# Weights loaded ahead of the key slots, every own-token product split in three, and the conditioning columns taken in pieces outside the weight ring

**Profile.** The page is one execution under the profiler, slowest core; times in us unless marked ns, Lnnn a source line. Parts: engine busy times, 40 slices in busy tenths (PEclk is TensorE's granted clock), DMA queues, the critical chain, the costliest instruction groups (busy, mean ns, idle before and its releaser), DMA issues.

```text
span 627.0 us, 11914 instructions; the slowest of 8 cores (603.6 to 627.0 us)
## 1 busy us (share of the span) xinstructions
PE 545.3 (87%) x5035; PEld 395.0 (63%) x5035; DVE 414.5 (66%) x864; ACT 268.4 (43%) x452; POOL 51.7 (8%) x89
## 2 busy tenths in 40 slices
PE   0185599998999999979999999999897888999895
PEld 0152399984455556445557777868675676787774
DVE  2432163314699999957789876489686669567775
ACT  2642622322431013214434654599256444555532
POOL 0001303002000103000010111300300000000000
PEclk9996598998999999969999999999899998999999
DMA  7969503019454378894646766737898487687840
GB/s 252 309 202 260 190 1 101 1 46 317 152 205 156 135 269 284 266 337 153 222 147 237 229 246 241 218 135 238 244 293 276 141 276 239 214 272 250 279 180 37
DMA packets 59426, 129.34 MB, mean 206 GB/s; under 512 B 3316, under 2 KB 6980, under 8 KB 59373
## 3 DMA queue, kind: packets, MB, share of 16 engines
q1 hardware_dynamic: 54589, 114.32, 55.1%
q0 software_dynamic: 4496, 14.06, 7.3%
q10 hardware_dynamic: 288, 0.20, 0.2%
HBM read 127.06 MB, written 1.51 MB: 205 GB/s over the span
## 4 chain that ended last, share of the span: by engine, by line
PE 67%; DMA 20%; ACT 5%; DVE 3%; issue 2%; POOL 2%; SPq 0%; ACTq 0%
PE ps L613 14%; DMA ring<-w 9%; PE ps L752 8%; PE ps L628 6%; PE ps L788 6%; PE ps L790 5%; PE ps L789 5%; DMA ring<-w_in 5%; PE ps L609 4%; PE ps L620 3%; PE ps L1119 2%; PE ps L941 2%; PE ps L672 2%; DMA ring<-w_ada 2%; DMA x<-x_keys 2%
## 5 line engine op out<-in xcount | busy, mean ns | idle before, releaser
L1257 ACT ACTIVATE hi<-ring 128x1024 fp32r<-128x1024 f32 x108 | 111.6, 1057 | 74.5 <-PE ps L790 74.1
L1779 DVE TENSOR_TENSOR ring_lo<-ring,hi 128x1024 fp32r<-128x1024 f32 x108 | 127.0, 1219 | 18.7 <-ACT hi L1257 14.6
L613 PE MATMUL ps<-ring,h_own 128*128 128x512 f32 x192 | 87.1, 608 | 0.0
L1760 DVE SCALAR_TENSOR_TENSOR conv<-apad,wdwT,conv 128x166 f32<-128x166 f32 x240 | 73.7, 384 | 0.0
L613 PEld LDWEIGHTS ps<-ring,h_own 128*128 128x128 f32 x192 | 36.5, 194 | 46.0 <-issue 45.9
L1717 DVE TENSOR_SCALAR_CACHE_REDUCE rel<-score,cand 128x1024 f32<-128x1024 f32 x31 | 39.7, 1279 | 1.1
L628 PE MATMUL ps<-ring,h_e 128*32 128x128 f32 x960 | 31.6, 287 | 6.3 <-DMA ring<-w_in 6.3
L788 PE MATMUL ps<-hi,t_hi 128*128 128x512 f32 x88 | 35.5, 404 | 1.7 <-DVE ring_lo L1779 1.5
L790 PE MATMUL ps<-ring_lo,t_hi 128*128 128x512 f32 x88 | 34.3, 390 | 0.0
L789 PE MATMUL ps<-hi,t_lo 128*128 128x512 f32 x88 | 34.3, 390 | 0.0
L628 PEld LDWEIGHTS ps<-ring,h_e 128*32 128x32 f32 x960 | 26.9, 115 | 11.7 <-DMA ring<-w_in 7.5
(11 more groups left out here) (424 smaller groups left out, 1024.7 us busy)
## 6 DMA issues: line engine op xcount, KB each, us to landing
ring<-w_in SPq DMA_DIRECT2D x17, 2048.0 KB, 12.6
ring<-w SPq DMA_DIRECT2D x16, 2048.0 KB, 10.3
ring<-w_ada SPq DMA_DIRECT2D x8, 2048.0 KB, 11.1
w_row<-w_ada POOLq DMA_DIRECT2D x16, 512.0 KB, 5.5
x<-x_keys SPq DMA_DIRECT2D x4, 1024.0 KB, 14.1
ring<-w_pb SPq DMA_DIRECT2D x2, 2048.0 KB, 11.7
ring<-w_pa SPq DMA_DIRECT2D x2, 2048.0 KB, 7.8
ring<-w_pc SPq DMA_DIRECT2D x2, 2048.0 KB, 9.7
```

Of the source, the lines that this page charges most:

```text
L613: last = nc.tensor.matmul(out, stationary(k), weights(k), start=(k == 0), stop=(k == n - 1))
L1257: nc.scalar.activation(hi[piece][:, :], ring[:, i % RING, PIECE * piece:PIECE * (piece + 1)], ACT.Copy).then_inc(hi_ok, 1)
L1760: ins = nc.vector.scalar_tensor_tensor(conv[:, k, :], line, tap, conv[:, k, :], ALU.mult, ALU.add)
L1779: nc.vector.tensor_tensor(ring_lo[:, at, on], ring[:, at, on], hi[piece][:, :].bitcast(F32), ALU.subtract).then_inc(lo_ok, 1)
```

**Old kernel.**

- median of 3 runs: 639.9 us (638.8 to 642.81)
- profiled execution: its time, its span: 629.04 us, 627.0 us
- TensorE (PE) busy: 545.3 us, 87%
- VectorE (DVE) busy: 414.5 us, 66%
- ScalarE (ACT) busy: 268.4 us, 43%
- GpSimd (POOL) busy: 51.7 us, 8%
- moved by DMA: 129.34 MB, mean 206 GB/s
- chain that ended last: PE 67%, DMA 20%, ACT 5%, DVE 3%

**Computes.**

```python
mod = silu(c) @ W['w_ada'] + W['b_ada']
sh1, sc1, g1, sh2, sc2, g2 = jnp.split(mod[:, None, :], 6, axis=-1)
h = rms_norm(x, W['g_norm1']) * (1 + sc1) + sh1
a_in, b_in, q, k, v, qi, ki, wi, gl = split_cols(h @ W['w_in'])
# A: GLU, causal depthwise conv of 31 taps, layer norm, silu, @ w_pa
# B: gelu, layer norm of v, masked 128x128 mixing, @ w_pb
# C: ReLU indexer scores all keys, top 256 (48 for the sample), attention over them, @ w_pc
m = gates[:, :, 0] * y_a + gates[:, :, 1] * y_b + gates[:, :, 2] * y_c
x = x + g1 * (m @ W['w_o'])
h2 = rms_norm(x, W['g_norm2']) * (1 + sc2) + sh2
x = x + g2 * (jnp.square(jax.nn.relu(h2 @ W['w_1'] + W['b_1'])) @ W['w_2'] + W['b_2'])
```

**Modification.** Token tiles are loaded one at a time: the extra rows and the own tile first, then four conditioning blocks, the key weights (in four pieces) and QI, and only then the seven other tiles. Each tile is transposed, modulated and split between the slots; ScalarE and VectorE modulate straight out of the transposes, and GpSimd no longer does. QI and Q0 are in the ring during the slots, and their sample products are made there. All own products of the input projection, and the first feed-forward block, are split. GpSimd makes the low parts of the first nine blocks, with a second set of high parts for every other one; VectorE makes the rest. Conditioning columns 6 to 9 no longer pass through the ring as blocks but as 16 chunks of 0.5 MB, like columns 4, 5, 10 and 11. The sample's top 48 are found by six rounds of `max` and five of `match_replace`, and the bitwise search works on the own scores alone. The taps are divided anew.

```diff
-STREAM = ([f"ada{i}" for i in ADA_FIRST] + ["KV", "KI"]
-          + [n for p in PROJ for n in [p] + [f"ada{ADA_AFTER[q]}" for q in ADA_AFTER if q == p]]
-          + BRANCH + ["W1_0"]
+STREAM = ([f"ada{i}" for i in ADA_FIRST] + ["QI", "KV"] + PROJ[1:] + BRANCH + ["W1_0"]
...
-SPLIT = [n for n in STREAM if n in BRANCH or n in SPLIT_IN or n[:2] in ("W1", "W2") and n != "W1_0"]
+SPLIT = [n for n in STREAM if n in PROJ or n in BRANCH or n[:2] in ("W1", "W2")]
...
+POOL_LOW = PROJ[:9]
+HI_SET = {n: int(n in POOL_LOW and R_IDX[n] % 2 == 1) for n in SPLIT}
...
-TAPS_FIRST, TAPS_NEXT, TAPS_LOW = CONV_W, 6, 4
+TAPS_FIRST, TAPS_NEXT, TAPS_LOW = 8, 6, 4
...
+            load_rows(SLOTS)
+            load_rows(OWN)
+            for name in STREAM[:4] + ["KV", "QI"] + STREAM[6:]:
                 if name == PROJ[0]:
+                    for t in range(OWN):
+                        if t == OWN - 1:
+                            sp.wait_ge(x_tr, 2)
+                        load_rows(t)
...
+            def low(name, pieces=range(PIECES)):
+                n, at = R_IDX[name], W_AT[name] % RING
+                pool.wait_ge(b_mm, G_IDX[name] + 1)
+                for piece in pieces:
+                    on = slice(PIECE * piece, PIECE * (piece + 1))
+                    pool.wait_ge(hi_ok, PIECES * n + piece + 1)
+                    nc.gpsimd.tensor_tensor(ring_lo[:, at, on], ring[:, at, on], higher(name)[piece][:, :].bitcast(F32), ALU.subtract)\
+                        .then_inc(lo_pool, 1)
...
+                if i + 3 <= SLOTS:
+                    rows_by_channel(i + 3)
+                if i == SLOTS - 3:
+                    pe.wait_ge(h_eva, SLOTS)
+                    pe.wait_ge(h_evd, SLOTS)
+                    for name, bank in (("QI", 6), ("Q0", 7)):
+                        landed(name)
+                        strips_product(bank, 0, sample_own, slot(name)).then_inc(b_mm, 1)
...
+            own.step(nc.vector.max(top8[:, :], score_s[:, :]))
+            for r in range(TOPK_S // 8 - 1):
+                own.step(nc.vector.match_replace(scratch[1], top8[:, :], score_s[:, :] if r == 0 else scratch[1], BELOW))
+                own.step(nc.vector.max(top8[:, :], scratch[1]))
...
-            for n in range(KT):
-                k = n // 2 + KT // 2 * (n % 2)
-                pe.wait_ge((h2_eva, h2_evd)[n % 2], n // 2 + 2)
-                last = nc.tensor.matmul(ps[:, 0, :], h2_a[:, k, :], slot("W1_0")[:, k, :], start=(n == 0), stop=(n == KT - 1))
-            last.then_inc(h_mm_a, 1)
             pe.wait_ge(a_evd, G_IDX["WO1"] - NPROJ + 1)
             pe.wait_ge(h2_split, 2)
+            split_product("W1_0", ps[:, 0, :], (t_hi, t_lo))
```

More of the change, by code:

```diff
@@ L238, in build_program @@
         o_h = region(4 * KT * OWN * P)
-        hT = put("hT", [P, KT, OWN * P], over=o_h)
-        hT_lo = put("hT_lo", [P, KT, OWN * P], F32R, over=o_h)
-        hi = [put(f"hi{i}", [P, PIECE], F32R, over=o_h + 4096 * i) for i in range(PIECES - 1)]
+        x_in = [put(f"x_in{t}", [P, D], over=o_h + 4096 * t) for t in range(OWN - 1)]
+        hk = [put(f"hk{t}", [P, KT, P], over=o_h + 4096 * t) for t in range(OWN - 1)]
+        hk_lo = [put(f"hk_lo{t}", [P, KT, P], F32R, over=o_h + 4096 * t) for t in range(OWN - 1)]
+        hi_a = [put(f"hi_a{i}", [P, PIECE], F32R, over=o_h + 4096 * i) for i in range(PIECES - 1)]
+        hi_b = [put(f"hi_b{i}", [P, PIECE], F32R, over=o_h + 12288 + 4096 * i) for i in range(PIECES - 1)]
         o_hi = region(4096)
-        hi.append(put(f"hi{PIECES - 1}", [P, PIECE], F32R, over=o_hi))
-        own_lo = put("own_lo", [P, KT, P], F32R, over=o_hi)
+        h_lo = put("h_lo", [P, KT, P], F32R, over=o_hi)
         gate_b = put("gate_b", [P, 3, 2, P], over=o_h + 12288)
@@ L280, in build_program @@
         qi_a = put("qi_a", [P, CB], over=o_i)
-        qi_b = put("qi_b", [P, P], over=o_i + 2048)
+        qi_b = put("qi_b", [P, P], over=o_q + 2048)
         qiT = put("qiT", [P, 4, P], over=o_i + 3072)
@@ L291, in build_program @@
         o_k = region(8192)
+        x_in += [put(f"x_in{t}", [P, D], over=o_k) for t in (OWN - 1, OWN)]
+        hk.append(put(f"hk{OWN - 1}", [P, KT, P], over=o_k))
+        hk_lo += [put(f"hk_lo{OWN - 1}", [P, KT, P], F32R, over=o_k), h_lo]
         kT = put("kT", [P, NKV, SEQ], over=o_k)
@@ L298, in build_program @@
         kiT = put("kiT", [P, SEQ], over=o_ki)
-        x_e = put("x_e", [P, D], over=o_ki)
+        x_in.append(put("x_e", [P, D], over=o_ki))
         m_a = put("m_a", [P, 2, CB], over=o_ki)
@@ L317, in build_program @@
         cache_conv_t = put("cache_conv_t", [P, D], over=o_g + 4096)
+        w_row_early = put("w_row_early", [P, 2, KT // 2, CHUNK_COLS], over=o_g)
+        hi_b.append(put(f"hi_b{PIECES - 1}", [P, PIECE], F32R, over=o_g + 8192))
         apad = put("apad", [P, KT, LINE])
@@ L323, in build_program @@
         row_sum.append(msb)
-        h_own = put("h_own", [P, KT, P])
+        o_own = region(4096)
+        h_own = put("h_own", [P, KT, P], over=o_own)
+        hi_a.append(put(f"hi_a{PIECES - 1}", [P, PIECE], F32R, over=o_own))
         h_e = put("h_e", [P, KT, P])
+        hk += [h_own, h_e]
         ident, pair, quad, mean_d, sel_p = (put(n, [P, P]) for n in ("ident", "pair", "quad", "mean_d", "sel_p"))
@@ L346, in build_program @@
         cnt = put("cnt", [P, 2])
+        top8 = put("top8", [P, 8])
         vst = put("vst", [P, 2, 4])
@@ L357, in build_program @@
         w_ld = [sem(f"w_ld{s}") for s in range(RING)]
-        x_ld = [sem(f"x_ld{i}") for i in range(5)]
-        kvi_ld = sem("kvi_ld")
+        x_ld = [sem(f"x_ld{t}") for t in range(SLOTS + 1)]
+        kvi_ld = [sem(f"kvi_ld{p}") for p in range(PIECES)]
+        lo_pool, glu_smp = sem("lo_pool"), sem("glu_smp")
+        row_wle = [sem("row_wle0"), sem("row_wle1")]
+        smp_mm = sem("smp_mm")
         row_wld = [sem("row_wld0"), sem("row_wld1")]
@@ L458, in load @@
                 elif name == "KV":
[L459 to L466, removed]
+                    sp.wait_ge(*used(STREAM[i - RING]))
+                    for piece in range(PIECES):
+                        on = slice(2 * piece, 2 * piece + 2)
+                        done = kvi_ld[piece] if piece < PIECES - 1 else w_ld[i % RING]
+                        sp.dma_start(kvi[:, on, 0:KI_AT], views["w_in"][:, on, C_K:C_K + KI_AT]).then_inc(done, 16)
+                        sp.dma_start(kvi[:, on, KI_AT:KVI], views["w_in"][:, on, C_KI:C_KI + KIW]).then_inc(kvi_ld[piece], 16)
                     return
@@ L507, in _ @@
                 load(name)
+                for n in range(*CHUNKS_WITH.get(name, (0, 0))):
+                    if n == 0:
+                        sp.wait_ge(set_tr, 3)
+                    wait(sp, row_used, n - 1)
+                    to, rows_of, done = row_part(n)
+                    sp.dma_start(to, rows_of).then_inc(done, 16)
             sp.wait_ge(y_ok, 1)
@@ L529, in _, with glu_samples, glu_own @@
                                     base=0, pattern=[[-1, P]], channel_multiplier=1).then_inc(ones_ok, 1)
[L531 to L536, removed]
+            def low(name, pieces=range(PIECES)):
[6 more added lines that the diff above has]
+                        .then_inc(lo_pool, 1)
+            def glu_samples(b):
+                pool.wait_ge(b_eva, G_IDX[f"VL{b}"] + 1)
+                nc.gpsimd.tensor_tensor(a_b[:, b, :], vl[1][:, :], sg[1][:, :], ALU.mult)
+                nc.gpsimd.tensor_tensor(a_h[:, b, :], vl[2][:, :], sg[2][:, :], ALU.mult).then_inc(glu_smp, 1)
+            def glu_own(b):
+                pool.wait_ge(a_eva, G_IDX[f"VL{b}"] + 1)
+                nc.gpsimd.tensor_tensor(a_a[:, b, :], vl[0][:, :], sg[0][:, :], ALU.mult).then_inc(glu_ok, 1)
+            low("QI")
             pool.wait_ge(set_eva, 4)
@@ L541, in _ @@
                                     base=0, pattern=[[0, KT], [1, P]], channel_multiplier=-1).then_inc(wm_ok, 1)
[L543 to L546, removed]
+            low("Q0")
             pool.wait_ge(kn_ok, 2)
@@ L555, in _ @@
             pool.dma_start(ki_smp, ki2_s[0:DEC, 0, :]).then_inc(kv_out, 16)
+            low("Q1")
+            low("GT0")
+            low("VL0")
             pool.wait_ge(kv_out, 16 * 6)
[L559 to L564, removed]
+            glu_samples(0)
+            low("GT1")
+            glu_own(0)
+            low("VL1")
+            glu_samples(1)
+            low("V0")
+            glu_own(1)
             pool.wait_ge(glu_ok, 2)
+            pool.wait_ge(glu_smp, 2)
             pool.dma_start(conv_own.rearrange("s (b c) -> s b c", c=CB), a_a[P - HIST:P, :, :]).then_inc(conv_out, 16)
@@ L568, in _ @@
                 pool.dma_start(halves(conv_smp, h), a_b[HB * (h + 1) - HIST:HB * (h + 1), :, :]).then_inc(conv_out, 16)
+            low("V1")
+            pool.wait_ge(row_used, EARLY_CHUNKS)
+            pool.wait_ge(o_used, PIECES * (R_IDX["V0"] + 1))
+            for m, v in enumerate((ln_v_g, ln_v_b)):
```

(112 more changed lines are left out.)

554 lines of the change are left out of this document (258 added, 296 removed).

**Outcome.** The kernel now needs 4.4% more time.

The changed kernel takes 656.7 us (median of 5 runs, 650.12 to 660.64), the kernel before 640.04 us beside it: 1.0436 times as long, 95% interval 1.0296 to 1.0575. On another chip, later, the same two took 651.6 and 632.2 us: 1.0318 (1.0252 to 1.0384). The changed kernel ran on these two chips alone, so beside the experiments on two further chips stands the kernel before only. On the chip of the first four experiments one die (four of the eight cores) ran at a lower TensorE clock in every execution, of the kernel before too, and on that of the next two some did, so for those six I read places in the traces of the cores with the highest clock and not medians alone.

The account below looks back on a forecast made before the run. TensorE was taken as the limit almost everywhere, busy 87% of the span, so its time and waits were summed: 640 - 27 (front) - 17 (own products) + 4 (ring waits), about 600 us, range 578 to 623.

Parts of the forecast that it names:

- a few us of waits for weights: Weight ring: with higher demand it waits somewhat more for DMA, entered as 4 us back in the sum.
- The front: Start to the end of the key slots: earlier slots and no QI wait, together about 27 us gained.
- The first slot: First key slot: start moves from 79.17 to about 55 us; transposes among the slots eat some 7 us of it.
- the wait for QI's weights: Behind the key slots: the 12.42 us wait goes, as QI and Q0 load under the slots.
- GpSimd 10.2 us a block, as much as TensorE's pace: Input blocks: nine low parts on GpSimd, about 10.2 us a block, matching TensorE's new pace of about 10.7.
- The removal of the sample's search: VectorE's search: loses 12.7 us of the sample's search, mostly making room for its five blocks' low parts.
- The rival named in the forecast: Input stage: GpSimd slowed beside VectorE's search, 20 us a block, kernel 648 us; slower by over 1% given 0.05.
- VectorE's 24 us mostly fit: VectorE: five blocks of four 1.21 us low pieces, 24 us, mostly fit as the search starts and ends earlier.
- The forecast's warning that the taps end close to TensorE: VectorE's convolution taps: said to end close to TensorE, with no separate size given.
- The own products: Thirteen more input blocks and the first feed-forward block split: 28 us at most, 15 to 18 counted after losses.
- The 5.05 us: TensorE's busy time for one split block, against 7.06 us at full precision; 2.0 us saved each.

Follow-up runs that it names:

- the first four experiments: Changed kernel with eight conditioning chunks thin, 665.3 us; GpSimd's low parts thin, 654.8; first feed-forward block unsplit, 657.1; these three at once, 649.8.
- the next two: Changed kernel with VectorE's low parts of U0, U1, GL0, GL1 thin, 659.7 us; with those and GpSimd's thin and the feed-forward block unsplit, 646.6.

**Why the prediction was wrong.**

**What it said.** That an earlier start of the key slots and no wait for QI behind them would give 27 us, and splitting the own products 15 to 18, minus a few us of waits for weights: 600 us, 578 to 623, faster with 0.91. It came out 16.7 us slower.

**The main cause.** Making the low parts, with the loads moved beside them, took more from VectorE, from ScalarE's order and from the chunk buffers than it gave TensorE. VectorE became the pace-setter from the index scores to the last convolution tap (39.44 of 40 us and 49.82 of 50 us busy on core 3 from 250 to 340 us, where it had been 28.49 and 43.85), and TensorE, full before from 290 to 340 us, waited. With GpSimd's low parts and those of the four input blocks given to VectorE cut to 16 of 1024 columns, the eight conditioning chunks beside GL0 and GL1 cut to a quarter and the first feed-forward block unsplit, the kernel took 629.7 us where on the same chip the changed kernel took 651.6 and the kernel before 632.2. So these four are worth 21.9 us, the size of the loss of 19.4. That is no full account of it: the cut chunks also spare 3 MB of some 129 that the kernel before did load, and other losses, named below, stay and eat the gain. Chunks and VectorE's four blocks together brought 8.4 us (643.2), GpSimd's part and the feed-forward block 13.5 more.

**The front: right at its start, lost behind it.** The first slot was put at 55 us and began at 58; the wait for QI's weights went. At the first index product the lead was 13 us by the median of cores (17 on core 1), not 27. The forecast carried a lead to the end as if nothing behind it could bind. By the start of VectorE's search for the top keys nothing was left of it: 34.5 us after the first index product, where it had been 21.5. ScalarE made high parts of the next block between the ReLUs of the index scores (1.05 us each), VectorE's scoring waited beside GpSimd, and the sample's top 48, 4.6 us, now came ahead of the search. With all four edits this stretch still took 30.2 us; what moving it back would give was not tried.

**"GpSimd 10.2 us a block, as much as TensorE's pace": the price was right, the conclusion failed.** A piece took 2.51 to 2.59 us by the mean of each core, 2.55 had been estimated. (TensorE's pace, put at 10.7 us, was 5.6, 3.6 and 1.9, 11.1.) What was missed, a cost put at nothing, is what it does to VectorE. With both at work the search's one-column update with two inputs took 718 ns on average instead of 164, a 1024-column one 3.30 us instead of 1.23, while the counting operation kept its 1279 ns. The Trainium skill, "SBUF — State Buffer", section "SBUF: two separate sides", says that GpSimd and VectorE share one pair of ports as an exclusive lock, which a VectorE operation needs if it runs in a two-port mode or, against a GpSimd operation that reads SBUF, if it has two inputs there, and that the later one waits for the whole instruction. The trace agrees for the operations with two inputs and for the count, which has one; a 1024-column comparison with one input and no sum waited too (2.84 us instead of 0.75), and no run shows which mode it runs in. With GpSimd's part thinned alone the search fell from 67.9 to 51.3 us and the first logits came some 10 us earlier. The removal of the sample's search, counted as 12.7 us off VectorE, was more than eaten: with it still inside, the search had taken 62.7 us before. The rival named in the forecast had GpSimd slow beside VectorE; it was VectorE that was slowed.

**"VectorE's 24 us mostly fit": wrong.** From the first logits to the mixing (the product behind the last gate block) VectorE was busy 99.0 us by the median of cores, where it had been 74.5: 9.4 us more of low parts and 15.7 more of convolution taps, which the low parts and the slowed search had pushed behind the logits. The forecast's warning that the taps end close to TensorE was the right one, priced at nothing. But VectorE was not alone at the limit. With its four added blocks thinned alone, the stretch went from 110 to 117 us only to about 107 on the cores with the highest clock; with the chunks thinned alone it did not move; with both it was 104.7, where the kernel before took 94.9.

**The chunks were not priced at all.** Conditioning columns 6 to 9 had come through the ring. Now all six gate blocks carry four chunks each where four blocks did. With two buffers a load starts only when a chunk has been used, and GL5's two halves are 9.6 to 10.9 us apart with little else left to do. Of the 17 us that logits to mixing lost, 7 come back with both edits. Of the 10 that stay, 6 are TensorE's own busy time (98.0 us where it was 92.3): the products of eight chunks more take 5 us and the folding of two column blocks 1.9, and its clock there is 0.97 where it was 1.00, against cheaper own products. The rest is waiting, by the trace for the chunks of the last blocks. No run tried either.

**The own products: mis-sized.** The 5.05 us came from a row that counted two of the three products. A block of 24 matmuls, here V0's on core 5, runs from 241.84 to 247.42 us, 5.6 us, with

```profile
L822 PE MATMUL ps<-hi_b,h_hi 128*128 128x512 f32 x8 | 3.2, 404 | 0.0
L823 PE MATMUL ps<-hi_b,h_lo 128*128 128x512 f32 x8 | 3.1, 390 | 0.0
L824 PE MATMUL ps<-ring_lo,h_hi 128*128 128x512 f32 x8 | 3.1, 390 | 0.0
```

So a block gives 1.5 us against 7.06, fourteen give 20, not 28 (an estimate from these two rows). One of them costs: with the first feed-forward block unsplit the stretch around it took 21 to 23 us, split 29, so it was minus 6 to 8 us where plus 2 had been counted.

**TensorE's clock.** Rows of the changed kernel, core 5 (length, busy matmul, weight load, VectorE, ScalarE, GpSimd, granted clock, DMA share, GB/s):

```profile
140.00:150.00 10.00, 8.92 (x95) 5.27 (x94) 7.16 (x8) 6.08 (x7) 4.42 (x7) 1.00 0.99 302
150.00:160.00 10.00, 2.55 (x12) 0.96 (x12) 9.52 (x4) 6.25 (x18) 10.00 (x4) 0.79 1.01 323
160.00:170.00 10.00, 7.40 (x50) 5.68 (x52) 8.35 (x24) 4.29 (x6) 1.43 (x1) 0.70 0.09 36
...
180.00:190.00 10.00, 2.48 (x18) 0.70 (x20) 9.47 (x21) 6.05 (x9) 1.96 (x1) 0.65 0.84 219
```

TensorE waits (6.5 us for the sample's scores, then 6.2 and 2.2 for the early chunks), its clock falls from 2.4 to 1.2 GHz for part of a stretch, and the work behind the wait runs slowly. The Trainium skill, "TensorE: Matmul & The Clock Gate", section "Part 1: The HAM clock gate", has the clock follow how busy TensorE has been; the rows agree. Adding busy time times (1 minus granted clock) over every 2 us of each core gives, as the median of cores, 11 us before and 32 in the changed kernel, and on the second chip 36 in the changed kernel and 29 with all four edits, while busy time stays at 542, 547, 548 and 543 us. So the cheaper products did not make TensorE's busy time shorter: by these sums about as much as they saved came back at the low clock, at the front (22 to 58 us) and behind each new wait. How much of it lies on the path was not tried by itself.

**What to carry to other kernels.**

Before work is taken off a full engine, ask of every engine that gets it what it is doing in that very stretch, and what the two share: a helper that keeps its own price can slow its neighbour by more. Count the loads that a stage must turn around, not their bytes, and look for a stage whose slack a moved transfer uses up. If a stage has two limits close together, an edit to one shows little or nothing; try both before clearing either. And check that a row counts all of an operation's parts before multiplying it by fourteen.

**What was not expected of the hardware.**

A VectorE operation with two inputs on a single column waits for what is left of a GpSimd instruction: on core 1 of the changed kernel it took 158 to 160 ns twelve times, some 800 ns fourteen times and 1.3 to 2.0 us five times, beside subtractions of mostly 2.4 us, while a 1024-column count with one input keeps 1279 ns. And a kernel whose own products are cheaper, but whose TensorE work is broken by waits, is busy as long as before: 547 us against 542.
